# Choice of experts on VectorE: 32-bit one-hot products, or 16-bit ones with heads innermost

## What was changed

The places and the experts' numbers become 16-bit unsigned integers, laid out with the heads innermost. The 0..15 pattern is stored in full (2048 elements a partition). The two halves lie in one buffer, and the sums over 16 are a tree of four additions over both halves at once, the last of them to 32-bit floats. Two scratch tensors now share `w2`.

```diff
-        idxf = sb("idxf", [P, PH, 2, TOPK])
+        ids_h = sb("ids_h", [P, 2, TOPK, PH], U16)
...
-        pos2 = sb("pos2", [P, 2, PH, TOPK], U32)
-        posf = sb("posf", [P, 2, PH, TOPK])
-        iota = sb("iota", [P, TOPK])
+        pos2 = w2[:].rearrange("p u k -> p (u k)").bitcast(U32)[:, 0:2 * NSEL].rearrange("p (i h k) -> p i h k", i=2, h=PH)
+        pos_h = sb("pos_h", [P, 2, TOPK, PH], U16)
+        places = sb("places", [P, TOPK, PH * TOPK], U16)
+        met = w2[:].rearrange("p u k -> p (u k)").bitcast(U16).rearrange("p (i m s) -> p i m s", i=2, m=TOPK)
...
-            nc.gpsimd.iota(iota[:], [[1, TOPK]], base=0, channel_multiplier=0,
+            nc.gpsimd.iota(places[:], [[1, TOPK], [0, PH * TOPK]], base=0, channel_multiplier=0,
...
-                did(v.tensor_copy(idxf[:], ids[:]))
+                did(v.tensor_copy(ids_h[:].rearrange("p i m h -> p h i m"), ids[:]))
...
-                did(v.tensor_copy(posf[:], pos2[:]))
+                did(v.tensor_copy(pos_h[:].rearrange("p i k h -> p i h k"), pos2[:]))
                 beside(21)
                 settle()
                 for i in range(2):
-                    did(v.tensor_tensor(oh[i], iota[:].unsqueeze(1).broadcast_to([P, PH * TOPK, TOPK]),
-                                        posf[:, i].rearrange("p h k -> p (h k)").unsqueeze(2)
-                                        .broadcast_to([P, PH * TOPK, TOPK]), ALU.is_equal))
+                    did(v.tensor_tensor(met[:, i], places[:], pos_h[:, i].rearrange("p k h -> p (k h)").unsqueeze(1)
+                                        .broadcast_to([P, TOPK, PH * TOPK]), ALU.is_equal))
                     beside(22 + i)
                 settle()
                 for i in range(2):
-                    o4 = oh[i].rearrange("p (h k) m -> p h k m", k=TOPK)
-                    did(v.tensor_tensor(o4, o4, idxf[:, :, i, :].unsqueeze(2).broadcast_to([P, PH, TOPK, TOPK]), ALU.mult))
+                    m4 = met[:, i].rearrange("p m (k h) -> p m k h", h=PH)
+                    did(v.tensor_tensor(m4, m4, ids_h[:, i].unsqueeze(2).broadcast_to([P, TOPK, TOPK, PH]), ALU.mult))
                     beside(24 + i)
                 settle()
                 if q > 3:
                     dve.wait_ge(turned, q - 3)
-                for i in range(2):
-                    did(v.tensor_reduce(res[:, i].rearrange("p h k -> p (h k)"), oh[i], AX.X, ALU.add))
-                    beside(26 + i)
+                for n in (8, 4, 2):
+                    did(v.tensor_tensor(met[:, :, 0:n], met[:, :, 0:n], met[:, :, n:2 * n], ALU.add))
+                    if n == 8:
+                        beside(26)
+                    settle()
+                did(v.tensor_tensor(res[:, 0:2].rearrange("p i h k -> p i k h"),
+                                    met[:, :, 0].rearrange("p i (k h) -> p i k h", h=PH),
+                                    met[:, :, 1].rearrange("p i (k h) -> p i k h", h=PH), ALU.add))
+                beside(27)
```

More of the change, by code:

```diff
@@ L14 @@
 U32 = mybir.dt.uint32
+U16 = mybir.dt.uint16
 P = 128
@@ L1968, in _ @@
                 cand, cand2 = (x.rearrange("p u k -> p (u k)").rearrange("p (h k) -> p h k", k=K2) for x in (w1, w2[:]))
-                oh = [x.rearrange("p u k -> p (u k)").rearrange("p (s m) -> p s m", m=TOPK) for x in (w1, w2[:])]
                 units = [(a, i) for a in range(PH) for i in range(2)]
```

## The computation

```python
top_s, top_i = lax.top_k(s, PEER_TOPK)                 # s: (T, 8, 2, 128)
cand_s = top_s[:, :, 0, :, None] + top_s[:, :, 1, None, :]
cand_i = top_i[:, :, 0, :, None] * PEER_KEYS + top_i[:, :, 1, None, :]
...
fin_s, pos = lax.top_k(cand_s, PEER_TOPK)              # over 16 * 16 candidates
fin_i = jnp.take_along_axis(cand_i, pos, axis=-1)
gate = jax.nn.softmax(fin_s, axis=-1)
```

## Where the time went without the edit

| what | value |
|---|---|
| time, median of 3 (lowest to highest) | 3377.58 us (3375.46 to 3383.75) |
| the profiled execution's own time | 3378.5 us |
| its span in the trace | 3376.8 us |
| granted clock of TensorE, mean | 0.984 |
| PE busy | 3263.5 us, 97% |
| DVE busy | 2548.2 us, 75% |
| ACT busy | 901.9 us, 27% |
| POOL busy | 803.2 us, 24% |

### One profiled run, no edit

How to read it: one execution, slowest core, us unless ns; L and a number is a source line. 1 busy time by engine, 2 the same in 40 slices (tenths; PEclk the granted TensorE clock), 3 DMA queues, 4 the chain that set the end, 5 groups by cost and what they waited for, 6 DMA issues and landing times. The chain is left out here.

```text
span 3376.8 us, 46045 instructions
## 1 busy us (share of the span) xinstructions
PE 3263.5 (97%) x17796; PEld 2870.7 (85%) x17796; DVE 2548.2 (75%) x5349; ACT 901.9 (27%) x1310; POOL 803.2 (24%) x629
## 2 busy tenths in 40 slices
PE   8999989899999999989999999998999999999998
PEld 7867755499999999989999999996888888888887
DVE  6611253422499999989888889866999999999996
ACT  4210300211122222224444444432222222222222
POOL 0000000000001101113333333342444444444440
PEclk9999989899999999999999999998999999999999
DMA  3020021311144444447888898899998998999893
GB/s 98 14 39 27 13 93 57 119 45 38 58 134 143 148 143 142 140 134 275 304 301 316 291 328 297 316 330 319 320 312 310 311 311 310 313 314 314 312 313 137
DMA packets 332962, 695.57 MB, mean 206 GB/s; under 512 B 34333, under 2 KB 194937, under 8 KB 326585
## 3 DMA queue, kind: packets, MB, share of 16 engines
q1 hardware_dynamic: 248600, 386.28, 33.6%
q0 software_dynamic: 84144, 306.35, 26.4%
HBM read 580.10 MB, written 110.64 MB: 205 GB/s over the span
## 5 line engine op out<-in xcount | busy, mean ns | idle before, releaser
L1780 POOL DMA_INDIRECT dr_row<-in_peer_v_dram,idx x288 | 428.5, 1488 | 581.7 <-DVE acc_s L1799 556.1
L1780 POOL DMA_INDIRECT gr_row<-in_peer_u_dram,idx x240 | 290.2, 1209 | 470.0 <-DVE raw L1789 451.2
L1799 DVE SCALAR_TENSOR_TENSOR acc_s<-dr_row,gate,acc_s 128x1024 f32<-128x1024 f32 x288 | 367.2, 1275 | 0.0
L2440 DVE TENSOR_TENSOR acc<-pd_po,acc 128x512 f32<-128x512 f32 x384 | 263.5, 686 | 103.6 <-PE pd_po L2499 97.3
L1789 DVE CUSTOM_DVE_ANT_0 gr_row<-gr_row,xs 128x1024 f32<-128x1024 f32 x240 | 287.9, 1216 | 3.0 <-DMA gr_row<-in_peer_u_dram,idx 3.0
L2207 DVE TENSOR_SCALAR pg_hot_i<-pg_iota,sel_t 128x128 f32<-128x128 f32 x768 | 212.9, 354 | 0.0
L2234 PE MATMUL pg_pw<-pg_hot_i,pg_hot_j 128*128 128x128 f32 x1536 | 200.6, 276 | 3.0 <-DVE pg_hot_i L2207 3.0
L496 PE MATMUL fr_a<-pj_w,h_t 128*128 128x256 f32 (+1 forms) x864 | 198.8, 392 | 0.9 <-PEq L177 0.9
L2234 PEld LDWEIGHTS pg_pw<-pg_hot_i,pg_hot_j 128*128 128x128 f32 x1536 | 192.7, 192 | 3.4 <-DVE pg_hot_i L2207 3.4
L496 PEld LDWEIGHTS fr_a<-pj_w,h_t 128*128 128x128 f32 (+1 forms) x864 | 170.5, 227 | 28.7 <-issue 6.7
L1780 POOL DMA_INDIRECT tr_row<-in_peer_u_dram,idx x48 | 57.7, 1202 | 536.3 <-DVE raw L1789 458.8
(11 more groups left out here) (488 smaller groups left out, 8002.2 us busy)
## 6 DMA issues: line engine op xcount, KB each, us to landing
room<-in_peer_v_dram SPq DMA_DIRECT2D x128, 512.0 KB, 4.6
room<-w_d SPq DMA_DIRECT2D x64, 768.0 KB, 6.9
room<-act_d SPq DMA_DIRECT2D x64, 768.0 KB, 9.4
ta_u<-in_peer_u_dram SPq DMA_DIRECT2D x64, 512.0 KB, 3.8
ga_u<-in_peer_u_dram SPq DMA_DIRECT2D x64, 512.0 KB, 7.3
act_d<-ta_a SPq DMA_DIRECT2D x128, 192.0 KB, 1.9
act_d<-ga_a SPq DMA_DIRECT2D x128, 192.0 KB, 4.6
w_d<-room SPq DMA_DIRECT2D x24, 1024.0 KB, 10.5
```

The source lines that it names most:

```text
L1780: pool.indirect_dma_start(self.buf[i % self.n][:], None, self.table, bass.IndirectOffsetOnAxis(ap=self.idx[:, col:col + 1], axis=0)).then_ ...
L1799: self.nc.vector.scalar_tensor_tensor(out=out, in0=self.buf[i % self.n][:], scalar=w[:, col:col + 1], in1=out, op0=ALU.mult, op1=ALU.add). ...
L2440: nc.vector.tensor_tensor(out, po[(OUTS * g + o) % NPO][:], out, ALU.add).then_inc(o_added, 1)
```

## On the chip

The edit hardly moved the run time (+0.17%).

The kernel after takes 3385.06 us in the median (3377.95 to 3395.22, 22 runs), the kernel before, in 22 runs beside it, 3380.82 us (3370.36 to 3384.52). The ratio is 1.0017, 95% interval 1.001 to 1.0024: slower by some 4 to 6 us, where 26 us less were forecast. The profiled execution of after has a span of 3384.7 us, 7.9 more than before.

What follows compares the result with a forecast made beforehand. TensorE was to set the pace of the choice, 63.5 us a tile against VectorE's 61; 8 tiles of 3.7 us are 29 us, less 3 us for waits that stay: 3377.6 - 26 = 3351 us, range 3344 to 3370.

Steps and rivals of the forecast that it cites:

- That VectorE's total per tile is what counts: In the choice, VectorE's work falls 6.0 us to about 61 us a tile, under TensorE's 63.5, so TensorE sets the pace.
- TensorE's idle time, 3.7 us a tile: In the choice, TensorE idles 3.7 us a tile for VectorE; winning this back over 8 tiles gives 29 us.
- Two elements at a time: VectorE's 16-bit comparisons and multiplications take 1.2 us each instead of 2.28; with the additions 7.7 us a tile instead of 13.7.
- Casts at 0.29 us: VectorE's casts in each tile of the choice stay near 0.29 us each.
- The rival of the prediction: On VectorE, 16-bit integers run one element a cycle; 14 us a tile, 3380 us; within 0.3% 0.14, slower 0.03.

## Afterwards

### Why the prediction was wrong

The main cause: the change speeds VectorE up where VectorE has slack, and not in the one stretch of each tile for which TensorE waits. That stretch grew by 0.1 us. TensorE's wait behind it was 1.63 to 1.80 us in seven of the eight tiles and became 1.96 us in all, and behind these waits TensorE's granted clock fell to half seven times in the stage instead of once. With the cast of the keys' numbers alone moved out of that stretch, the changed kernel took 3374.1 us instead of 3385.1, with no fall of the clock behind a wait; the kernel before took 3378.2 us beside it. So the cast and the falls behind it made the kernel slower, and the slack is why the rest of the change won next to nothing.

**That VectorE's total per tile is what counts.** The prediction set 61 us of VectorE's work against 63.5 us of TensorE's and concluded that TensorE would set the pace and win its idle time back, but for 3 us. This is the step that failed. The two engines are tied at points inside a tile, at the 14 low parts: subtractions on VectorE that need TensorE's transposes, and that TensorE's next transposes wait for. VectorE cannot start its fifth low part before TensorE has made the transposes for it, and TensorE cannot go on past the tenth before VectorE has got through the searches between: 28.8 us without a pause before, 28.9 after, with no comparison, product or sum of the change in it, only one cast. What VectorE saves behind the tenth it spends waiting: its waits for the high parts rose from 4.0 to 46.2 us between 1000 and 1480 us. The trace of before showed this already: TensorE's waits came once per tile and always ahead of the subtraction, before the first comparison. With the low parts placed evenly by VectorE's working time, the changed kernel took 3358.5 us and TensorE had no idle time between 1000 and 1480 us; the kernel before with its low parts placed so took 3372.1. So the change has a gain of 13.6 us, about half of the 26 forecast, and where the low parts stood hid it.

**TensorE's idle time, 3.7 us a tile.** This was read twice too large. The 26.3 us added the waits of the weight loads to those of the matmuls, which wait at the same time for the same thing. The matmuls waited 12.4 us in that window, 1.8 a tile, and 14.0 us in the whole stage. So TensorE needed 65.4 us a tile and not 63.5. In the changed kernel without any wait (low parts placed by working time) it took 64.7; why TensorE's own work is shorter there is not shown.

**Two elements at a time.** The prediction had the 16-bit forms run at two elements where the 32-bit ones do one. This held: 1.21 us against 2.28 for comparisons and products, and 7.8 us for all of them with the tree, against 7.7 forecast. The Trainium skill, "VectorE: DVE Perf Modes", on what the automatic choice checks, says two results a cycle when every tensor is 16-bit with step one; this trace agrees, for comparison, product and sum of unsigned integers, and for the product also with a run of only 8 elements inside.

**Casts at 0.29 us.** The prediction left them as they were. They take 0.76 and 0.75 us when they write 16-bit elements with the heads innermost. That took 0.9 us of the 6.0 saved, so 5.1 us a tile were left, in busy time (45.9 us over nine tiles). In the waited-for stretch the cast costs far less than its duration: the search behind it starts 0.35 us after it (1062.28 and 1062.63 us), and the stretch is 28.9 us with it and 28.6 without.

**The granted clock.** It stood nowhere in the sum. Between the first and the last tile's subtraction after has six falls and before one (the seventh of after begins at 1492.5 us, behind the last subtraction). Five more falls are 8.5 us at 1.7 each, or 7.3 at the 1.46 us by which the tiles with a fall were longer in the mean; eight waits of 1.96 us instead of 14.0 us in all are 1.7 more. Against that, in the one tile of after without a fall TensorE's part is shorter (67.04 - 1.96 = 65.1 us against 65.4), some 2.4 us over eight tiles. That makes 6.6 to 7.8 us as an estimate, and the stage grew by 7.3 us over those eight tiles. The Trainium skill, "TensorE: Matmul & The Clock Gate", Part 1, says that the gate passes either half or all of the pulses; the rows agree, 0.50 or 1.00.

**The rival of the prediction**, that 16-bit integers run no faster than 32-bit floats, came near the measured time (3380 us) and was wrong in its mechanism. A time alone would have seemed to confirm it.

**When a wait brings a fall.** Four traces (before, after, after with the keys' cast moved, before with one more cast) have 14 waits of 1.96 or 1.97 us, and two of them no fall behind. The traces' records of the clock show that the place in time counts beside the length. In after the falls begin at 1014.65, 1082.92, 1151.18, 1219.45, 1355.98, 1424.25 and 1492.52 us, all on one beat of 68.27 us. The one missing would have begun at 1287.72, and the wait there lasted from 1285.89 to 1287.85, across that instant; the other waits ended 0.2 to 1.1 us ahead of it. Before with one more cast has the same beat (1075.29, 1143.56, 1211.82, 1348.36), and its wait without a fall, 1278.33 to 1280.30, lies across 1280.09. In the same trace the three waits of 1.81 us ended ahead of such an instant (at 1006.86, 1416.58 and 1483.92, the instants being 1007.02, 1416.63 and 1484.90) and had no fall. The last ended 0.98 us ahead, between two waits of 1.97 us that ended 0.73 and 1.09 us ahead and did have one, so the length counts too. A tile of after with a fall takes 68.3 to 68.6 us, nearly the beat; so its waits come at nearly the same place of it again and again, which may be why the falls come in a row.

What stays open: which length between 1.81 and 1.96 us is enough, and why TensorE's own work in a tile is 0.3 to 0.7 us shorter beside the 16-bit forms.

### What to carry to other kernels

Where one engine serves another at fixed points of its own work, find which of these points is waited for, and from which point on the serving engine works without a pause up to it; as long as that wait stands, only work between the two is worth shortening, whatever the busy shares say. Place such services by the server's working time, not by its number of steps: here that took 26.6 us off the changed kernel (3385.1 to 3358.5) and 6.1 off the one before (3378.2 to 3372.1), and the relief, worth less than nothing without it, was worth 13.6 us with it. And count waits on one queue of an engine alone, not on weight loads and matmuls together.

### What was not expected of the hardware

A wait of TensorE that is 0.2 us longer can cost 1.7 us: behind waits of 1.63 to 1.81 us the granted clock never fell (0 of 18), behind waits of 1.96 or 1.97 us it fell to half for 3.4 us (12 of 14); the two exceptions lay at another place in time.

Operations that write few elements with a stride were dear on VectorE: the cast of 256 elements to 16 bits with a stride took 0.76 us against 0.29 for the one to 32-bit floats in order, and the last sum of the tree, 256 elements to 32-bit floats with a stride, took 0.61 us, more than the 0.43 us of the one before it with 512 in order. In both the type written changes with the order, and no run changes the order alone.
